# A four-layer streaming encoder on eight cores: where two RMS norms are summed, where one is taken, and the order of some additions and loads

### Which function is being tuned?

```python
def trunk(x, ...):
    for layer in range(4):
        h = rms_norm(x, norm_mix_g[layer])
        if layer % 2 == 0:                       # layers 0 and 2
            z = h @ w_in                         # u, v (gelu) and the pooling input: 3 x 512 wide
            v = layer_norm(gelu(z_v), ...)
            ya = gelu(z_u) * (w_s @ v + b_s)     # chunk gating, blocks of 128 frames
            yb = (multiscale_pool(z_b) @ b_pool_w) * b_scale   # windows 2, 4, 8, 16
            y = concat(ya, yb) @ w_out
        else:                                    # layers 1 and 3
            ...                                  # two gated convolutions
        x = x + y
        h = rms_norm(x, norm_ffn_g[layer])
        x = x + square(relu(h @ w_ff1[layer])) @ w_ff2[layer]   # 1024 -> 4096 -> 1024
    return rms_norm(x, final_norm_g), ...        # and the states

def rms_norm(x, g):
    return x * rsqrt(mean(x * x) + 1e-6) * g
```

### Which lines change?

Six edits. (1) Layer 2: the sum, the Ln and the Exp of the mixer norm of tile 4 are taken in tile 2; its squares and GpSimd's additions stay in tile 1. (2) Layer 0: the mixer norm of tile 2 is summed on TensorE. (3) Layer 0: so is the MLP norm of tile 0. The 8 products of each stand between the output projection's; ScalarE squares in two runs. (4) Even layers, first unit of the MLP: VectorE adds an output row and makes a row of h in turn. (5) Odd layers: GpSimd adds the squares of the MLP norm of tile 0 ahead of a load that stood before them. (6) The pooling product waits for a signal of its own weights.

```diff
@@ -385,6 +385,7 @@
     GM = cnt("gmask_landed", 16)
     TBL = cnt("table_cell_written")
     GWT = cnt("gate_weights_landed", 16)
+    PWT = cnt("pool_weights_landed", 16)
     LNT = cnt("lntab_landed", 16)
     STP = cnt("pool_state_landed", 16)
     STC = cnt("c_state_landed", 16)
@@ -468,7 +469,7 @@
 
     def direct(l, which, j):
 
-        return which == "xe" or l % 2 == 0 and which == "ffn" and j == 1 or l == 0 and which == "mix" and j < 2 or which == "fin" and j in (0, NT - 1)
+        return which == "xe" or l % 2 == 0 and which == "ffn" and j == 1 or l == 0 and which == "mix" and j < 2 or l == 0 and (which, j) == ("ffn", 0) or l == 0 and (which, j) == ("mix", 2) or which == "fin" and j in (0, NT - 1)
 
     def sum_key(l, which, j):
         return (l, which, "sqd", j, KC - 1) if direct(l, which, j) else (l, which, "sq", j)
@@ -609,7 +610,7 @@
                 ins.then_inc(*GRP.inc((l, "rowsum", v)))
 
         def poolw(l, j, n):
-            slab_wait((l, "EC"))
+            w.wait_ge(PWT, l)
             for g in range(4):
                 b = newbank((l, "poolw", j, g), AEV, (l, "yb", j, g))
                 w.wait_ge(DMX, (l, "pooled", j, g))
@@ -643,14 +644,29 @@
                         ins = pe.matmul(PS(bank[(l, "Z", j, g)], 16, c0=T0), lhsT=RA(slot_of[(l, "Z")], k, g),
                                         rhs=hs(k, T0 + 3 * 512 + 80, 16), start=(k == 0), stop=(k == KC - 1))
                     ins.then_inc(*GRP.inc((l, "Zx", j, g)))
-            if (l, j) not in ((0, 1), (0, NT - 1)):
+            if (l, j) not in ((0, 1), (0, NT - 1), (2, 1)):
                 for which, i in even_squares(l, j, False):
                     norm(l, which, i)
-            if j > 0:
-                wout_even(l, j - 1, range(0 if (l, j) == (0, 1) else 4, 8))
-            if (l, j) in ((0, 1), (0, NT - 1)):
-                for which, i in even_squares(l, j, False):
-                    norm(l, which, i)
+            if (l, j) == (2, 2):
+                norm(l, "mix", 4)
+            if (l, j) == (0, NT - 1):
+                for k in range(4):
+                    norm_part(l, "ffn", 0, k)
+                for o in range(4, 8):
+                    wout_even(l, j - 1, range(o, o + 1))
+                    if o < 6:
+                        norm_part(l, "ffn", 0, 2 * o - 4)
+                        norm_part(l, "ffn", 0, 2 * o - 3)
+            elif (l, j) == (0, 1):
+                wout_even(l, 0, range(0, 2))
+                for k in range(4):
+                    norm_part(l, "mix", 2, k)
+                wout_even(l, 0, range(2, 6))
+                for k in range(4, KC):
+                    norm_part(l, "mix", 2, k)
+                wout_even(l, 0, range(6, 8))
+            elif j > 0:
+                wout_even(l, j - 1, range(4, 8))
             for c in range(4):
                 proj(l, "U", j, c, OUT0[l], AEV, (l, "u", j, c))
                 if late and c % 2 == 1:
@@ -974,23 +990,32 @@
             ng = len(vgroups(l, j))
             if l == 0 or j > 0:
                 v_gelu(l, j)
-            if (l, j) != (0, 1):
+            if (l, j) == (0, NT - 1):
+                for k in range(4):
+                    square_k(l, "ffn", 0, k)
+            elif (l, j) != (0, 1):
                 for which, jj in even_squares(l, j, False):
                     squares(l, which, jj)
             for g in range(4):
                 if (l, j, g) == (0, 0, 2):
                     for k in range(0, 4):
                         square_k(l, "mix", 1, k)
-                if (l, j) == (0, 1) and g >= 2:
-                    for k in range(4 * g - 8, 4 * g - 4):
+                if (l, j, g) == (0, 1, 2):
+                    for k in range(KC):
                         square_k(l, "mix", 2, k)
+                if (l, j, g) == (0, NT - 1, 2):
+                    for k in range(4, KC):
+                        square_k(l, "ffn", 0, k)
                 zcopy(l, j, g)
             if (l, j) == (0, 0):
                 for k in range(4, KC):
                     square_k(l, "mix", 1, k)
                 rstd(l, "mix", 1)
-            for which, jj in even_squares(l, j, False):
-                rstd(l, which, jj)
+            if (l, j) == (2, 2):
+                rstd(l, "mix", 4)
+            if (l, j) != (2, 1):
+                for which, jj in even_squares(l, j, False):
+                    rstd(l, which, jj)
             if l > 0 and j == 0:
                 rstd(l, "mix", 3)
             table(AF.Gelu_apprx_tanh)
@@ -1700,9 +1725,9 @@
                     prev = (p, j)
                     if p == 0 and i == 0:
                         if l % 2 == 0:
-                            add_x(l, ("W",), NT - 1, range(0, 4))
-                            norm(l, "ffn", 1)
-                            add_x(l, ("W",), NT - 1, range(4, KC))
+                            for o in range(KC):
+                                add_x(l, ("W",), NT - 1, range(o, o + 1))
+                                norm_k(l, "ffn", 1, o)
                             v_rows5(l)
                         else:
                             add_x(l, ("W2",), NT - 2, range(6, 8))
@@ -1767,7 +1792,7 @@
                 i, b = l // 2, slot_base(name)
                 pool.dma_start(out=ring[:, b:b + 1024], in_=wTm_d[:, i * 1024:(i + 1) * 1024]).then_inc(*GWT.inc((l, 0)))
                 pool.dma_start(out=ring[:, b + 1024:b + 2048], in_=wTs_d[:, i * 1024:(i + 1) * 1024]).then_inc(*GWT.inc((l, 1)))
-                pool.dma_start(out=ring[:, b + 2048:b + 2560], in_=poolw_d[:, i * 512:(i + 1) * 512]).then_inc(*SLAB[s].inc(name))
+                pool.dma_start(out=ring[:, b + 2048:b + 2560], in_=poolw_d[:, i * 512:(i + 1) * 512]).then_inc(*PWT.inc(l))
                 pool.dma_start(out=ring[:, b + 2560:b + 4096].bitcast(F32), in_=btab_d[:, i * 768:(i + 1) * 768]).then_inc(*SLAB[s].inc(name))
                 return
             dst = ring[:, s * SLOTW:(s + 1) * SLOTW]
@@ -1867,6 +1892,8 @@
             early = 3 if (l, j) == (0, NT - 1) else 2 if l == 0 and j > 0 else 1
             rest = []
             for which, jj in even_squares(l, j, False):
+                if direct(l, which, jj):
+                    continue
                 n = norm_span(l, which, jj)[1]
                 rest.append(((l, which, jj), n, sq_terms(n, [(l, which, jj, k) for k in range(KC)]), (l, which, "sq", jj)))
                 for k in range(1, early):
@@ -1898,9 +1925,9 @@
                 if s == 22:
                     load(1)
                 if s == 28:
+                    norm(l, "ffn", 0)
+                if s == 30:
                     load(1)
-                if s == 30:
-                    norm(l, "ffn", 0)
                 if s == 37:
                     norm(l, "ffn", 1)
             load(2)
```

### What does the profiler show before the change?

One profiled execution on the slowest core, in us unless ns is written; L12 is line 12 of the kernel. 1 busy time (PEld: TensorE's weight loads), 2 busy tenths in 40 slices (PEclk: granted clock), 3 DMA queues, 4 the chain that ended last, 5 costly groups with the idle time before them and its releaser, 6 DMA issues.

```text
span 3070.3 us, 46366 instructions; the slowest of 8 cores (3058.4 to 3070.3 us)
## 1 busy us (share of the span) xinstructions
PE 2959.2 (96%) x15883; PEld 1431.3 (47%) x15883; DVE 1732.3 (56%) x2684; ACT 981.3 (32%) x1932; POOL 548.4 (18%) x469
## 2 busy tenths in 40 slices
PE   7889999999999999999999999999999999999998
PEld 3344445444344545445444445454444445445444
DVE  6887533347556773333686674343574667533347
ACT  4443111123553331111344431111346534211123
POOL 3223000013321220000331130000242213100012
PEclk9999999999999999999999999999999999999999
DMA  9042214041551303123030323041125303213013
GB/s 224 14 59 32 39 18 57 1 56 18 114 101 27 51 8 55 23 35 56 8 64 1 60 31 55 1 57 28 28 51 121 71 14 56 35 21 56 7 22 124
DMA packets 117970, 145.76 MB, mean 47 GB/s; under 512 B 12208, under 2 KB 90944, under 8 KB 117488
## 3 DMA queue, kind: packets, MB, share of 16 engines
q0 software_dynamic: 79360, 107.21, 22.7%
q1 hardware_dynamic: 38384, 35.58, 4.3%
HBM read 205.41 MB, written 11.90 MB: 71 GB/s over the span
## 4 chain that ended last, share of the span: by engine, by line
PE 82%; DVE 8%; issue 4%; DMA 2%; ACT 2%; POOL 1%; another core or an unknown queue 1%; SPq 0%; DVEq 0%; ACTq 0%; POOLq 0%
PE ps L827 31%; PE ps L793 30%; PE ps L598 11%; PE ps L688 3%; DVE h_sb L1276 3%; PE ps L709 2%; PE ps L627 2%; DVE ws L1692 2%; PE ps L699 2%; PE ps L725 1%; POOL acc L1799 1%; DMA ring<-w_in_odd 1%; DVE x_sb L1288 1%; DMA ring<-w_in_even 1%
## 5 line engine op out<-in xcount | busy, mean ns | idle before, releaser
L827 PE MATMUL ps<-ws,ring 128*128 128x512 bf16 (+5 forms) x5088 | 1036.1, 363 | 11.5 <-DVE x_sb L1288 5.9
L793 PE MATMUL ps<-h_sb,ring 128*128 128x512 bf16 (+5 forms) x5120 | 1034.1, 362 | 10.9 <-DVE ws L1476 10.9
L1288 DVE TENSOR_TENSOR x_sb<-ps,x_sb 128x512 f32<-128x512 f32 (+5 forms) x880 | 513.4, 639 | 625.8 <-PE ps L827 599.9
L1199 ACT ACTIVATE ws<-ps 128x512 f32<-128x512 f32 (+5 forms) x640 | 359.7, 562 | 1364.6 <-PE ps L793 1310.9
L793 PEld LDWEIGHTS ps<-h_sb,ring 128*128 128x128 bf16 x5120 | 501.1, 98 | 529.4 <-issue 14.1
L827 PEld LDWEIGHTS ps<-ws,ring 128*128 128x128 bf16 x5088 | 496.5, 98 | 537.6 <-issue 32.5
L1692 DVE TENSOR_TENSOR ws<-ws 128x512 bf16<-128x512 f32 (+3 forms) x624 | 466.6, 748 | 421.8 <-ACT ws L1199 420.8
L598 PE MATMUL ps<-h_sb,ring 128*128 128x512 bf16 (+7 forms) x2240 | 467.5, 365 | 14.4 <-DMA ring<-w_in_odd 6.0
L598 PEld LDWEIGHTS ps<-h_sb,ring 128*128 128x128 bf16 x2240 | 217.2, 98 | 249.7 <-issue 33.1
L1276 DVE SCALAR_TENSOR_TENSOR h_sb<-x_sb,ptab_sb,nrs 128x512 bf16<-128x512 f32 (+6 forms) x328 | 308.3, 971 | 20.7 <-ACT nrs L917 20.5
L1799 POOL TENSOR_TENSOR acc<-acc,sqb 128x512 f32<-128x512 f32 (+8 forms) x205 | 272.7, 1330 | 125.5 <-ACT sqb L881 108.0
(11 more groups left out here) (161 smaller groups left out, 1279.0 us busy)
## 6 DMA issues: line engine op xcount, KB each, us to landing
ring<-w_ff POOLq DMA_DIRECT2D x64, 1024.0 KB, 11.0
ws<-ws SPq DMA_DIRECT2D x96, 135.0 KB, 2.8
ring<-w_in_odd POOLq DMA_DIRECT2D x10, 1024.0 KB, 12.7
ring<-w_in_even POOLq DMA_DIRECT2D x6, 1024.0 KB, 16.0
yT<-x_sb SPq DMA_DIRECT2D x6, 1024.0 KB, 4.2
ring<-w_out_even POOLq DMA_DIRECT2D x4, 1024.0 KB, 29.6
x_sb<-xin POOLq DMA_DIRECT2D x2, 2048.0 KB, 50.2
ring<-w_out_odd POOLq DMA_DIRECT2D x4, 1024.0 KB, 14.2
```

The costliest lines, as they stand in the source:

```text
L793: ins = pe.matmul(PS(b, n), lhsT=RA(s, k, c % 4), rhs=hs(k, c0, n), start=(k == 0), stop=(k == KC - 1))
L827: ins = pe.matmul(PS(bs[o - o0], n), lhsT=RB(s, k % 4, o), rhs=ACTB(k, n), start=(k == 0), stop=(k == KC - 1))
L1199: act.activation(out=RT(q, n), in_=PS(bank[(l, "1", p, j, c)], n), func=AF.Relu).then_inc(*AEV.inc((l, "relu", p, j, c)))
L1288: dve.tensor_tensor(out=xs(o, c0, n), in0=PS(bank[(l, *name, "mm", j, o)], n), in1=xs(o, c0, n), op=ALU.add).then_inc(*XUP.inc((l, *name, ...
```

### What were the times without the change?

| | us |
|---|---|
| median of 3 runs | 3072.44 |
| lowest, highest | 3069.15, 3615.04 |
| the profiled execution: its time, its span | 3072.01, 3070.3 |
| spans of the 8 cores in it | 3058.4 to 3070.3 |
| TensorE busy with matmuls | 2959.2 (96%) |
| VectorE, ScalarE, GpSimd busy | 1732.3, 981.3, 548.4 |
| mean granted clock of TensorE, 8 cores | 0.988 to 0.992 of full |

### What was expected?

The prediction took TensorE, busy for 96% of the span, as the bound. Gains of 5.5, 5.5 and 5 us, with the other terms at 0, took 16 us off 3072.4, giving 3056 us, range 3046 to 3066.

### What happened to the run time?

| | before | after |
|---|---|---|
| median of 4 runs, us | 3071.44 | 3041.81 |
| lowest | 3069.15 | 3040.15 |
| the profiled execution: time, span | 3072.01, 3070.3 | 3043.24, 3041.7 |
| mean span of its 8 cores | 3064.9 | 3034.0 |
| TensorE busy, slowest core (6 before, 7 after) | 2959.2 (96%) | 2956.8 (97%) |

A forecast was written before the change was run, and what follows sets the result against it.

The forecast's parts named there:

- Sums ahead of a load in the odd layers: Odd layers, GpSimd's sums taken earlier: TensorE waits for none of them there, so 0 us.
- Additions and rows in turn: First MLP unit, layers 0 and 2: the 3.00 us wait and slow products shrink, 2.5 us each, 5 us gained.
- The MLP norm of layer 0 on TensorE: End of layer 0's mixer: 8.33 us idle read as waiting for the first MLP slab; net 5.5 us gained.
- Layer 2's sum a tile later: Layer 2, tile 1: up to 9.2 us come off, VectorE's pooling and gating take some back; 5.5 us gained.
- Layer 0's tile 1, whose next norm went to TensorE: Layer 0, tile 1: the 3.64 us wait falls away, but the idle time moves a few microseconds later; 0.
- The pooling signal: Pooling product's own signal: its later products wait for u's banks anyway, so 0 us.
- strongest other side: Extra products and a later MLP slab in odd layers cost more than the waits give; time 3075 us.

### Why the gain was twice the forecast

The main cause of the 30 us is that TensorE lost idle time at seven places, and the slow products behind it; the forecast put three of the places at nothing, in layers 1 and 3 (9.4 us) and around tile 1 of layer 0 (up to 3.4), and priced the two in the first MLP units of layers 0 and 2 at half (10.5 us where it had 5). One term erred the other way, the MLP norm of layer 0 (0.7 us where it had 5.5), and hid 4.8 us of the miss. What a term gained is read as the change of the time that TensorE takes from the start of one stage to the start of the next, mean of 8 cores; stages that no edit touches show up to 1 us. Term by term:

**Sums ahead of a load in the odd layers: forecast 0, measured 9.4 us (this step failed, and it is the largest miss).** The prediction said that TensorE waits for none of these sums. That is true and beside the point. GpSimd runs its instructions in the program's order; one was a slab load that waited 43.39 us for TensorE to be done with the old slab, and the additions of squares stood behind it. The kernel gives ScalarE two buffers of squares, so it stood 13.83 us at its third square until GpSimd had read the first. VectorE stood 10.88 us for ScalarE, and TensorE stood 2.47 us for ScalarE and then 1.25 and 0.64 us for VectorE, in layer 1. The list of waits of before had the waits for ScalarE as 4.7 us in total, one in each odd layer; the prediction passed over them. With that one exchange alone the kernel's ratio was 0.9975 (interval 0.9962 to 0.9988), with 4.7 and 4.9 us in the two layers; a stretch around the stop fell from 35.2 to 30.4 us in layer 1 and from 41.5 to 37.1 in layer 3, on every core alike. With only the first of seven additions ahead of the load it took the same 30.4 and 37.1 us (4 cores read), so the freed buffers are the cause and not an earlier sum. The Trainium skill's page "PSUM — Partial Sum Buffer", section "Engine vs sequencer instructions", says that the queues of ScalarE, VectorE and GpSimd are strictly first in, first out; the trace agrees, with 43.39 us of idle time before the load and the addition at once behind it.

**Additions and rows in turn: forecast 5 us, measured 9.3 in the time and 10.2 in the stages with that edit alone, 10.5 in the whole change (the term was mis-sized).** The mechanism was right and the size was half. VectorE had made all of h before the last additions, and the forecast named the wait and the slow products behind it, but took 2.5 us for each layer, less than the idle time alone. TensorE pays twice for a stop. Before, it stood 3.00 us, and the next 32 products took 7.47 us where 32 alike take 5.79. The views of busy time by stretch show the granted clock for it, on the same core. Before (stretch in us, length; busy time of TensorE's products, its loads, VectorE, ScalarE, GpSimd; then the granted clock, the share of DMA, GB/s): the stop from 255.5, and the products behind it.

```profile
core 6: us, PE busy (x) PEld busy (x) DVE busy (x) ACT busy (x) POOL busy (x), PEclk, DMA share, GB/s
...
255.50:258.40 2.90, 0.00 (x0) 0.00 (x0) 2.79 (x6) 1.32 (x2) 0.00 (x0) 1.00 1.03 102
258.50:265.70 7.20, 7.20 (x32) 3.59 (x33) 1.50 (x4) 0.00 (x0) 0.00 (x0) 0.76 1.11 139
```

After, the same 32 products with no stop ahead of them:

```profile
251.90:257.60 5.70, 5.67 (x33) 3.20 (x34) 1.68 (x4) 1.32 (x2) 0.00 (x0) 1.00 1.14 148
```

A granted clock of 1.00 is the upper of the two levels, 2.4 GHz; 0.76 is a mixture with the lower one, 1.2 GHz. In layer 2 it is 1.06 and 2.93 us of waits, and 7.44 against 4.94 us, on core 6 of before:

```profile
1770.12 4.94 PE L827 MATMUL ps<-ws,ring 128*128 128x352 bf16 x32
1776.12 0.38 PE L579 MATMUL ps<-accb,ones 128*128 128x512 bf16 x1 [1.06 <-DVE x_sb L1288]
1779.42 7.44 PE L827 MATMUL ps<-ws,ring 128*128 128x352 bf16 x32 [2.93 <-DVE x_sb L1288]
```

So the terms were 3.2 + 1.7 = 4.9 us (0.20 us of it ahead of the norm's product) and 4.0 + 2.5 = 6.5, less what remains after: 11.4 at most, and 10.2 came in the stages with the edit alone.

**The MLP norm of layer 0 on TensorE: forecast 5.5 us net, measured 0.7 (this step failed).** The prediction overruled the trace. The row named VectorE's gating as what ended TensorE's 8.33 us wait at the start of the MLP; since the first bank seemed free 5 us earlier, the prediction read the wait as one for the MLP's first weight slab, which GpSimd issued late, behind its additions. But the MLP's products begin again at bank 0, and in this layer bank 0 holds the last of the four gating products, not the first. With the slab issued 11 us earlier the wait still ended with VectorE's read of that bank: the read ended at 217.16 us and TensorE went on at 217.41. With nothing changed but the banks taken on in order, the MLP started 5.1 us sooner (ratio 0.9985, interval 0.9972 to 0.9997). The norm on TensorE took the wait from 8.33 to 6.34 us, since VectorE reached the gating reads at 211.21 us and not at 214.89 while TensorE's mixer ended only 1.8 us sooner; its added products took most of that back.

**Layer 2's sum a tile later: forecast 5.5 us, measured 6.8.** The mechanism held: of 9.2 us at most, 2.4 were taken back and not 3.7. With this edit alone TensorE, on core 6, waits 1.27 us for VectorE where it waited 7.67, and then 0.49, 0.81 and 0.39 us for VectorE before the next tile.

**Layer 0's tile 1, whose next norm went to TensorE: forecast 0, measured 2.0 us up to tile 4 with the two layer 0 norms alone and 3.4 in the whole change (this step failed too).** The forecast was right that the gain table ends VectorE's wait, at 82.37 us before and 82.73 after, and that TensorE then waits there (6.01 us on core 6). It took the idle time as moved and not shortened. It missed that GpSimd no longer adds in that stretch. VectorE's first two table products took 3.03 us before, with GpSimd adding, and 1.29 after; so its additions started at 85.15 us and not at 86.53, the 32 products of u behind the stop ran in 7.18 us and not in 8.75, the idle time in front of tile 2 fell from 2.21 to 1.56 us, and tile 2's first 32 products ran in 7.07 us and not in 8.75. With the two norms alone the rows are alike: 1.29 us for the table products, additions from 85.52 us, 1.34 us of idle time and 7.07 us for the products. The Trainium skill's page "SBUF — State Buffer", section "SBUF: two separate sides", says that a VectorE instruction with two inputs in SBUF and a GpSimd instruction that reads SBUF lock one shared pair of ports against each other for a whole instruction; the 3.03 against 1.29 us agree.

**The pooling signal: forecast 0, and none is seen.** The first product behind the pooling products starts at 51.1 us, and at 51.15 before (mean of 8 cores); this edit was not run alone.

**The range** of 3046 to 3066 us failed because it was laid around the sum as if each term could only err by a few us of give-back. The terms that were set to 0 had no upside in it. Of the strongest other side, that extra products and a later slab in the odd layers cost more than the waits give, the slab cost nothing that a stage shows, and the extra products only shrank the gain of the MLP norm.

### What carries over to other kernels?

Follow an engine's queue and not only its results: a load that must wait, placed ahead of short work in the same queue, holds up every engine that shares a buffer with that work, and the critical engine shows it as a short wait for someone two steps away. When the profile names what ended a wait, count the PSUM banks (restarts of the rotation too) before calling the name wrong. When a stop of TensorE is priced, add the slow products behind it: here 1.6 to 2.5 us for stops of 3 to 8 us, and nothing at one stop of 2.5 us.

### What did the runs show of the hardware?

- The slow products do not scale with the stop. On core 6, in layer 2 of the kernel before, a stop of 7.67 us was followed by 32 products 1.55 us too long (6.49 against 4.94); a stop of 2.93 us, with one short product between it and a stop of 1.06, by 32 that were 2.5 us too long (7.44 against 4.94). A stop of 2.21 us in layer 0 was followed by 32 products in 8.75 us at a granted clock of 0.80, one of 1.56 us after the change by the same 32 in 7.07 at 1.00. But a stop of 2.47 us in layer 1 was followed by 16 products in 3.61 us at 1.00, as where there is no stop; no run here separates what makes the difference.
- A row of h (two inputs in SBUF, 512 columns) takes VectorE 0.75 us with GpSimd idle and 1.22 us with GpSimd adding (five of the seven such rows; the other two took 1.32 and 1.79), core 6 of after, layer 0:

```profile
235.92 0.75 DVE L1301 SCALAR_TENSOR_TENSOR h_sb<-x_sb,ptab_sb,nrs 128x512 bf16<-128x512 f32 x1 [0.91 <-ACT nrs L933]
237.02 0.62 DVE L1313 TENSOR_TENSOR x_sb<-ps,x_sb 128x448 f32<-128x448 f32 x1 [0.35 <-PE ps L704]
...
241.58 1.22 DVE L1301 SCALAR_TENSOR_TENSOR h_sb<-x_sb,ptab_sb,nrs 128x512 bf16<-128x512 f32 x1
242.73 0.61 DVE L1313 TENSOR_TENSOR x_sb<-ps,x_sb 128x448 f32<-128x448 f32 x1
```

  The additions between them, with one input in PSUM, stay at 0.61 and 0.62 us in both. Taking sums from GpSimd can thus speed VectorE up, even where GpSimd itself has time to spare: in tile 1 of layer 0 two table products with both inputs in SBUF took 3.03 us with GpSimd adding and 1.29 without.
